# Wide stationary operands in the RWKV inversion: one matmul of 128 weight columns for two of 64

**Profiler page.** One profiled execution on the slowest core, in us unless ns is written; L12 is line 12 of the kernel. 1 busy time (PEld: TensorE's weight loads), 2 busy tenths in 40 slices (PEclk: granted clock), 3 DMA queues, 4 the chain that ended last, 5 costly groups with the idle time before them and its releaser, 6 DMA issues. The chain is left out here.

```text
span 5544.5 us, 89787 instructions
## 1 busy us (share of the span) xinstructions
PE 4587.4 (83%) x38202; PEld 3517.5 (63%) x38202; DVE 2619.6 (47%) x4076; ACT 1615.9 (29%) x2683; POOL 498.8 (9%) x483
## 2 busy tenths in 40 slices
PE   6999878888885877956888577777999999787999
PEld 4888667777774555732222354446888878576787
DVE  4556566766664763530000325554444222376553
ACT  3222223322222553320000313333223121464322
POOL 0000010110100653000000001210000000000000
PEclk8999989899996898978999887778999999898999
DMA  6656700000001103318999220002122223212232
GB/s 231 224 190 226 249 28 13 13 13 13 17 5 49 33 33 132 105 47 329 422 422 373 101 72 16 16 16 95 58 65 63 71 91 118 90 58 72 84 100 94
DMA packets 169377, 616.47 MB, mean 111 GB/s; under 512 B 24176, under 2 KB 37488, under 8 KB 143664
## 3 DMA queue, kind: packets, MB, share of 16 engines
q1 hardware_dynamic: 155136, 548.22, 27.7%
q0 software_dynamic: 13872, 62.92, 2.9%
HBM read 533.32 MB, written 77.75 MB: 110 GB/s over the span
## 5 line engine op out<-in xcount | busy, mean ns | idle before, releaser
L1745 PE MATMUL f_acc<-f_a_lo,f_w_hi 128*128 128x512 f32 x4048 | 1037.4, 359 | 65.0 <-DVE f_a_lo L1967 29.9
L1745 PEld LDWEIGHTS f_acc<-f_a_lo,f_w_hi 128*128 128x128 f32 x4048 | 668.3, 190 | 187.0 <-issue 43.9
L1745 PE MATMUL f_acc<-f_a_lo,f_w_lo 128*128 128x512 f32 x2288 | 687.9, 356 | 0.0
L1734 DVE TENSOR_TENSOR f_w_lo<-f_w_raw,f_w_hi 128x1024 fp32r<-128x1024 f32 (+1 forms) x176 | 228.3, 1298 | 538.8 <-ACT f_w_hi L1729 538.8
L1745 PEld LDWEIGHTS f_acc<-f_a_lo,f_w_lo 128*128 128x128 f32 x2288 | 379.4, 190 | 66.0
L1729 ACT CAST f_w_hi<-f_w_raw 128x1024 fp32r<-128x1024 f32 (+1 forms) x176 | 194.7, 1107 | 613.7 <-DMA f_w_raw<-in_ffn_w_up 219.9
L1745 PE MATMUL i_acc<-i_x_hi,i_w_hi 128*128 128x512 f32 (+1 forms) x1024 | 307.4, 356 | 16.3 <-DVE i_x_lo L2500 11.9
L335 DVE COPY_PREDICATED rw_work<-rw_mask_x,rw_big 128x512 f32<-128x512 uint8 x288 | 238.3, 879 | 157.1 <-PE rw_big L626 151.9
L1745 PE MATMUL i_acc<-i_x_hi,i_w_lo 128*128 128x512 f32 (+1 forms) x1024 | 309.6, 358 | 0.0
L1745 PE MATMUL i_acc<-i_x_lo,i_w_hi 128*128 128x512 f32 (+1 forms) x1024 | 305.9, 355 | 0.0
L1389 PE MATMUL ex_big<-ex_w,ex_xe_now 128*64 128x512 f32 x1024 | 237.3, 618 | 75.5 <-DMA ex_w<-in_exp_w 75.5
(11 more groups left out here) (522 smaller groups left out, 8389.4 us busy)
## 6 DMA issues: line engine op xcount, KB each, us to landing
ex_w<-in_exp_w SPq DMA_DIRECT2D x192, 1024.0 KB, 17.5
i_mod_rows<-in_ada_rows SPq DMA_DIRECT2D x128, 512.0 KB, 4.9
f_w_raw<-in_ffn_w_up SPq DMA_DIRECT2D x88, 512.0 KB, 3.5
i_w_raw<-in_w_in_both SPq DMA_DIRECT2D x44, 512.0 KB, 3.8
f_w_raw<-in_ffn_w_down SPq DMA_DIRECT2D x32, 704.0 KB, 4.0
i_w_raw<-in_w_in_lat SPq DMA_DIRECT2D x40, 512.0 KB, 4.6
pt<-i_stage POOLq DMA_DIRECT2D x22, 768.0 KB, 5.8
f_w_raw<-in_hgrn_w_both SPq DMA_DIRECT2D x24, 512.0 KB, 3.6
```

Of the source, the lines that this page charges most:

```text
L1734: dve.tensor_tensor(self.view(self.w_lo, u), self.view(self.w_raw, u), self.view(self.w_hi, u).bitcast(F32), ALU.subtract).then_inc(self.r ...
L1745: op = pe.matmul(acc[:, a:b], part[:, k], xs[:, k0 + k, a:b], start=(first and k == 0 and part is w_hi and xs is x_hi), stop=(last and k = ...
```

**Old kernel.**

- median of 2 runs: 5536.02 us (5534.8 to 5537.25)
- the profiled execution's own time: 5546.16 us
- its span: 5544.5 us
- TensorE matmul busy (PE): 4587.4 us, 83%
- weight load busy (PEld): 3517.5 us, 63%
- VectorE / ScalarE / GpSimd busy: 47% / 29% / 9%
- mean granted TensorE clock: 0.902

**Task.**

```python
def step(s, inp):
    r_t, w_t, k_t, v_t, kk_t, a_t = inp
    sa = jnp.einsum('bhvk,bhk->bhv', s, -kk_t)
    s = s * w_t[:, :, None, :] + sa[..., None] * (kk_t * a_t)[:, :, None, :] + v_t[..., None] * k_t[:, :, None, :]
    return s, (jnp.einsum('bhvk,bhk->bhv', s, r_t) if with_output else None)
```

**Change tried.** In `left`, `right` and `values` the two matmuls for the two halves of the output partitions, each with 64 weight columns, become one matmul with all 128. The results, the banks, the waits and the signals stay.

```diff
-                def in_halves(b, q, m, lv):
-                    part = big[m[0]:m[1], b, q:q + 64]
+                def packed_out(b, q, lv):
+                    part = big[:, b, q:q + 64]
                     return part if lv in (0, 6) else part.rearrange("p (x w) -> p x w", w=1 << lv)
...
                     for d, c, h, q in matrices(u):
-                        for m in HALF:
-                            last = pe.matmul(in_halves(T_BANK[n % 2], q, m, lv), mg[:, slot(BA, d, c, h), m[0]:m[1]],
-                                             work_ap(xs_at + ((d * 6 + c) * 2 + h) * CH + (d << lv), split(lv)), start=True, stop=True)
+                        last = pe.matmul(packed_out(T_BANK[n % 2], q, lv), mg[:, slot(BA, d, c, h)],
+                                         work_ap(xs_at + ((d * 6 + c) * 2 + h) * CH + (d << lv), split(lv)), start=True, stop=True)
...
-                        for m in HALF:
-                            if lv < LEVELS - 1:
-                                pe.matmul(in_halves(X_BANK[n % 2], q, m, lv), work_ap(x_at + m[0], [[1, 64]]),
-                                          t1_ap(n % 2, t_at + (d << lv), split(lv)), start=True, stop=True)
-                        for m in HALF:
-                            last = pe.matmul(in_halves(XT_BANK[n % 2], q, m, lv), t1_ap(n % 2, t_at + m[0], [[1, 64]]),
-                                             work_ap(x_at + ((1 - d) << lv), split(lv)), start=True, stop=True)
+                        if lv < LEVELS - 1:
+                            pe.matmul(packed_out(X_BANK[n % 2], q, lv), work_ap(x_at, [[1, CH]]),
+                                      t1_ap(n % 2, t_at + (d << lv), split(lv)), start=True, stop=True)
+                        last = pe.matmul(packed_out(XT_BANK[n % 2], q, lv), t1_ap(n % 2, t_at, [[1, CH]]),
+                                         work_ap(x_at + ((1 - d) << lv), split(lv)), start=True, stop=True)
...
                     for d, c, h, q in matrices(u):
-                        for m in HALF:
-                            last = pe.matmul(big[m[0]:m[1], X_BANK[u % 2], q:q + 64], mg[:, slot(KA, d, c, h), m[0]:m[1]], vt[:, c, 64 * h:64 * h + 64], start=True, stop=True)
+                        last = pe.matmul(big[:, X_BANK[u % 2], q:q + 64], mg[:, slot(KA, d, c, h)], vt[:, c, 64 * h:64 * h + 64], start=True, stop=True)
```

**After the run.** Run time went up by 6.9%.

The changed kernel takes 5911.62 us (median of 2 runs, 5903.17 to 5920.07) against 5536.02 us before. The two medians give a ratio of 1.0678; the ratio on record is 1.0687, with a 95% interval of 1.065 to 1.0724. The profiled execution took 5903.17 us, its span is 5901.5 us.

The account below looks back on a forecast made before the run. The prediction took TensorE to bound the inversion: changed matmuls go from 414 to 445 us to 810 us, adding 365 to 396 us, a few perhaps won back, to 5536 us. Forecast 5915 us, range 5845 to 5970 us.

Parts of the forecast that it names:

- TensorE sets the pace, so its time reaches the end: Inversion of one tile: PE busy 46.07 of 47 us, VectorE 29.29, ScalarE 10.35; TensorE's gain or loss reaches the end nearly whole.
- The halves run side by side: Inversion before the change: consecutive narrow records on lower and upper weight columns seem to overlap, a half pair costing 57 to 61 ns.
- A wide record costs 111 ns, read from another stage: Changed inversion matmuls: a start every 111 ns, as for eight records of the same shape in the state-space stage.
- The weight load sets it, and the stream is hidden: Wide records: the load of 128 weight columns sets the 111 ns pace, with the 64-column stream hidden beneath it.
- The sum: Inversion matmuls: 14592 records at 414 to 445 us become 7296 at 810 us, adding 365 to 396 us to 5536 us.
- The rival: Inversion: 111 ns belongs to state-space accumulation into one bank, a wide record takes 58 ns; about 5535 us, within 2%: chance 0.08.

**Why the prediction was right.**

The main cause: a wide record (one of the two that a float32 matmul leaves in the trace) has 128 weight columns and starts every 111.7 ns, because its weight load sets the pace, whereas two records of 64 weight columns on the two halves of the array load and run side by side in 58 ns. The change halved the changed records from 14592 to 7296 and nearly quadrupled the time for each, from between 28 and 30.5 ns to 111.7 ns.

**TensorE sets the pace, so its time reaches the end: right, nearly whole.** In a stretch of 47 us of the inversion it was busy 46.07 us before and 47.00 us after, at full granted clock. The eight inversions together took 384.9 us more, while the spans of the two traces differ by 357.0 us and the medians by 375.6 us. VectorE and ScalarE only waited longer: ScalarE's wait for `left` rose from 310.5 to 633.8 us in all.

**The halves run side by side: said with "seem", now shown.** With the same narrow matmuls issued by halves, all lower ones of a unit and then all upper ones, a record within one half takes 58 ns in place of 29, and the kernel took 5816.73 us, about 5% over the kernel before. Nothing but the order had changed. What holds a narrow record at 58 ns, its load or its stream, no run separates.
On this the Trainium skill, "TensorEngine Tiling (Array Packing)", section "Key Properties", says that different tiles of the array can execute weight loads and matmuls in parallel. The trace agrees, with two starts in 58 ns where the halves alternate.

**A wide record costs 111 ns, read from another stage: right, 111.7 ns, but one of the two readings was lucky.** It rested on eight records of the same shape, 64 moving on 128 weight columns, in the state-space stage. From their 1.00 us the prediction took off 0.22 us, the length of a narrow record, and divided by 7. The last of the eight lasts 275 ns, so the row gives (1.00 - 0.275) / 7 = 104 ns, because the second record starts only 59 ns after the first; the other six intervals are 111.7 ns each. The eight weight loads, the second reading, do give (0.97 - 0.19) / 7 = 111 ns. With 104 ns the forecast would have been some 50 us lower. The eight records in the trace of the kernel before (shortest, median and longest in ns):

```profile
L1134 PE MATMUL ss_big<-ss_xdt,ss_seg x8: 222/275/275, 1824.8 to 1825.5; 128*128 128x64 f32 x8
```

**The weight load sets it, and the stream is hidden: right.** With an extra wide matmul of 96 weight columns ahead of each, that one costs 83 to 85 ns a record, three quarters of 111.7 ns. With an extra one of 32 in place of 64 moving columns, that one costs 111 ns at full clock, no less. Neither a fixed price nor the stream nor a sum of both fits these two.
The Trainium skill, "TensorE: Matmul & The Clock Gate", section "LDWEIGHTS (loading the stationary operand)", gives a load time that goes with the weight columns alone, columns / 1.2 in ns, from which 107 ns for 128 and 80 ns for 96 are estimated. At full granted clock the traces agree but for a few ns on each record (111.7, and 83 to 85); at half of it they do not, where a wide record took 215 ns.

**The sum: right, and closer than its terms allow.** It forecast 365 to 396 us more; the medians differ by 375.6 us, and 5911.62 us lies 3.4 us under the forecast of 5915 us. The cost of a narrow record was known only as 28.4 to 30.5 ns, which is 31 us. Two things that it gave no size also worked against each other: the fall of the clock in one of the eight inversions, 9.7 us, and some 15 us that came back between the inversions. So the 3.4 us are luck in part.

**The rival, that the 111 ns came from the state-space stage, whose matmuls add on to one bank, and that a wide record costs the 58 ns of a pair: fell.** The wide matmuls of the inversion each start their own sum (`start=True`), and still take 111.7 ns.

Two expectations of runs missed. The order by halves was to cost about 420 us and cost 275 us, since at each turn the next matmuls on the other half start beside the last ones (50.4 ns a record on average, between 58 and 29). And the matmuls with 32 moving columns were to add 810 us and added 2294 us, since the granted clock fell to half; only the pace in the trace could be used.

**What to carry to other kernels.**

Count a short float32 matmul by its weight columns as well as by its moving ones: with 64 or 32 moving columns and 128 weight columns the load was the price here, and the stream was free under it. Two matmuls of 64 weight columns, issued alternately to the two halves of the output partitions, did the same work in about half the time; fewer instructions are no gain there, and the order of issue is part of the design. Read the pace from the starts of a run of records, not from durations (222 and 275 ns) or busy shares (83% and 84%).

**What the hardware showed beyond that.**

TensorE's clock can fall while the engine is busy. With the extra matmuls of 32 moving columns, PE waited 0.59 us before the first inversion and was busy from 756.82 us on, 2.00 of 2 us on both sides of 760 us; there the granted clock went from 1.00 to 0.50, the lower of its two levels. The inversion stayed mostly at it (0.50 from 860 to 907 us, busy 47.00 of 47 us), and the execution's mean was 0.742.

The changed kernel, with 64 moving columns on every load of 128, met the same once. In seven of its eight inversions the granted clock was 1.00 throughout. In the fifth, busy 113.70 of 113.7 us after a wait of 0.92 us, it was 0.50 from 1434 to 1438 us and 1.00 again from 1455 us on, and that inversion took 113.7 us in place of 104.0. A wait of 0.59 us stood before the first inversion too, where the clock stayed at 1.00. In the kernel before, with narrow records, and in the one with the extra matmuls of 96 weight columns it was 1.00 in all eight.

So wide loads that hide a shorter stream cost no more time by themselves, and then doubled the time of a record through the clock, for a part of one inversion in one kernel and for most of every inversion in the other. What exactly the clock answers to was not tried.
